# The sample's query projection in four column groups, and gates without halo columns

**Profiler page.** The page is one execution under the profiler, slowest core; times in us unless marked ns, Lnnn a source line. Parts: engine busy times, 40 slices in busy tenths (PEclk is TensorE's granted clock), DMA queues, the critical chain, the costliest instruction groups (busy, mean ns, idle before and its releaser), DMA issues.

```text
span 967.0 us, 19246 instructions; the slowest of 8 cores (958.8 to 967.0 us)
## 1 busy us (share of the span) xinstructions
PE 872.9 (90%) x6811; PEld 496.6 (51%) x6878; DVE 531.6 (55%) x1379; ACT 507.7 (53%) x926; POOL 161.0 (17%) x273
## 2 busy tenths in 40 slices
PE   5589899999999999999999999977778886799998
PEld 2356554455557667666754445533333444444444
DVE  3388842268854433445433768998395979212121
ACT  2487942245558997210047664468989885500000
POOL 2046540012112111122000000013111111110000
PEclk9799999999999999999999999999999998899999
DMA  9979439964126879599642222040000006596544
GB/s 203 287 218 200 145 58 145 162 99 79 24 36 119 142 121 161 105 162 163 111 84 49 44 45 44 2 88 1 1 1 2 1 1 98 120 175 174 148 137 111
DMA packets 28734, 98.31 MB, mean 102 GB/s; under 512 B 7257, under 2 KB 9313, under 8 KB 22881
## 3 DMA queue, kind: packets, MB, share of 16 engines
q0 software_dynamic: 9792, 59.05, 36.9%
q1 hardware_dynamic: 18850, 38.02, 13.4%
HBM read 145.22 MB, written 10.81 MB: 161 GB/s over the span
## 4 chain that ended last, share of the span: by engine, by line
PE 71%; ACT 12%; DMA 7%; DVE 5%; issue 3%; POOL 1%; SPq 0%; ACTq 0%; DVEq 0%; POOLq 0%
PE psum L1043 28%; PE psum L1215 11%; PE psum L902 11%; ACT t L1808 3%; DMA t<-w_kv 3%; ACT t L1810 3%; PE psum L952 3%; DVE t L1487 3%; PE psum L878 3%; PE psum L967 2%; DMA t<-xall 2%; PE psum L969 2%; PE psum L931 2%; DMA t<-t 1%; PE psum L1114 1%
## 5 line engine op out<-in xcount | busy, mean ns | idle before, releaser
L1043 PE MATMUL psum<-t,t 128*128 128x384 bf16 (+1 forms) x1920 | 303.9, 312 | 0.0
L1043 PEld LDWEIGHTS psum<-t,t 128*128 128x128 bf16 x1920 | 180.5, 98 | 101.6 <-issue 17.4
L1808 ACT ACTIVATE t<-psum 128x1024 bf16<-128x1024 f32 x140 | 140.8, 1026 | 46.3 <-PE psum L952 33.4
L1487 DVE TENSOR_SCALAR_CACHE_REDUCE t<-t,t 128x512 bf16<-128x512 f32 (+6 forms) x98 | 151.4, 1545 | 2.9
L902 PE MATMUL psum<-t,t 128*128 128x512 bf16 x560 | 127.7, 379 | 0.8
L1215 PE MATMUL psum<-t,t 128*128 128x512 bf16 x500 | 110.4, 379 | 0.7
L1810 ACT ACTIVATE t<-psum 128x1024 bf16<-128x1024 f32 x72 | 73.5, 1023 | 31.5 <-PE psum L969 31.4
L967 PE MATMUL psum<-t,t 128*128 128x512 bf16 x144 | 56.4, 392 | 34.7 <-DVE t L1503 13.8
L1657 DVE TENSOR_TENSOR t<-psum,t 128x512 f32<-128x512 f32 (+1 forms) x36 | 22.8, 635 | 113.6 <-PE psum L1215 102.5
L902 PEld LDWEIGHTS psum<-t,t 128*128 128x128 bf16 x576 | 54.5, 98 | 59.7
L1215 PEld LDWEIGHTS psum<-t,t 128*128 128x128 bf16 x512 | 49.8, 98 | 59.0
(11 more groups left out here) (211 smaller groups left out, 1158.5 us busy)
## 6 DMA issues: line engine op xcount, KB each, us to landing
t<-w_f POOLq DMA_DIRECT2D x20, 1024.0 KB, 11.1
t<-xall SPq DMA_DIRECT2D x17, 1024.0 KB, 16.9
t<-w_q POOLq DMA_DIRECT2D x4, 2048.0 KB, 17.9
t<-w_out POOLq DMA_DIRECT2D x4, 2048.0 KB, 18.4
t<-xall SPq DMA_DIRECT2D x32, 256.0 KB, 5.3
y_own<-t SPq DMA_DIRECT2D x32, 256.0 KB, 3.7
t<-w_kv POOLq DMA_DIRECT2D x4, 592.0 KB, 23.0
v_own<-t SPq DMA_DIRECT2D x8, 128.0 KB, 4.8
```

Source lines behind the costliest of these rows:

```text
L1043: ins = pe.matmul(ps[bk][:, 0:nn], lhsT=Wf[l % NF][:, kt, sub * 128:(sub + 1) * 128], rhs=xnT_own[:, kt, c0:c0 + nn], start=kt == 0, stop= ...
L1487: chain(v.tensor_scalar(out=jb[:, 0:nk], in0=IS[p][:, 0:nk], scalar1=bis[:, 6:7], scalar2=None, op0=ALU.is_ge, op1=ALU.add, accum_out=bis[ ...
L1808: ac.activation(out=Rh[ORD[i] % 5], in_=PP[i % 2], func=AF.Relu)._wait_ge(s_qk, ORD[i] + 1).then_inc(s_rl, 1)
```

**Old kernel.**

| what | before |
|---|---|
| time, median of three | 968.73 us |
| span of the profiled execution, slowest core | 967.0 us (cores 958.8 to 967.0) |
| TensorE matmul busy | 872.9 us, 90% of the span |
| VectorE, ScalarE, GpSimd busy | 531.6, 507.7, 161.0 us |
| query projection (L902) | 131.9 to 272.5 us; in the chain of waits 11% of the span |
| gate and convolution groups (L1043) | 272.9 to 634.8 us; 28% of the span |
| mean granted TensorE clock, share of full | 0.977 on the slowest core |
| four transposes of a query job in the chain of waits | 0.22 us |

**Task.**

```python
p = split_proj(rmsnorm(x, norm_in) @ w_in)
q = partial_rope(rmsnorm(p["q"].reshape(Bn, T, N_HEADS, HEAD_DIM), g_q), pos, ROPE_DIM)
qi = partial_rope(p["q_idx"].reshape(Bn, T, N_IDX_HEADS, IDX_DIM), pos, IDX_ROPE_DIM)
...
attn = attn_fn(q, k, v, qi, ki, wi)          # top-256 keys by indexer score, then attention
conv, new_buf = short_conv(p["c"] * p["h"], conv_buf, w_conv)
mix = jnp.concatenate([attn * jax.nn.silu(p["z_attn"]),
                       p["b"] * conv * jax.nn.silu(p["z_conv"])], axis=-1)
return x + mix @ w_out, k, v, ki, new_buf
```

**Change tried.** For tile 8 a query job now computes 32 tokens instead of 128, and the 512 weight columns in four groups of 128 (one head each), into PSUM partitions 32q to 32q+31. The eviction, normalisation, rotation and transposes of these four jobs work on 128 columns instead of 512, with the rotation tables of the four positions repeated in each group of 32 rows. Groups of kinds za and bz (gates and B) take 260 instead of 276 columns in the last token chunk.

```diff
+    def f_cols(kind, ch):
+        return 260 if ch == 2 and kind != "hc" else CHW[ch][1]
...
             def q_mm(m):
...
+                if i == 8:
+                    for kt in range(16):
+                        for q in range(4):
+                            ins = pe.matmul(ps[QBANK[m % 4]][32 * q:32 * q + 32, 0:128], lhsT=xnT_own[:, kt, 1024:1056],
+                                            rhs=(WqB if b_ % 2 else WqA)[:, kt, 128 * q:128 * q + 128], start=kt == 0, stop=kt == 15,
+                                            tile_position=(0, 32 * q))
+                    ins.then_inc(s_qmm, 1)
+                    return
...
             def q_transposes(m):
...
-                for j in range(4):
+                for j in range(1 if qjobs[m][1] == 8 else 4):
                     ins = pe.transpose(out=psb[bk][:, j * 128:(j + 1) * 128], in_=kb[js][:, j * 128:(j + 1) * 128],
                                        identity=ident_b)
...
             def unit_mm(u):
                 kind, f, ch = units[u]
-                c0, nn = CHW[ch]
+                c0, nn = CHW[ch][0], f_cols(kind, ch)
...
             # VectorE (normalise and rotate a query job)
+                nb = 1 if i == 8 else 4
...
-                    for h in range(4):
+                    for h in range(nb):
                         ins = v.scalar_tensor_tensor(out=tq[js][:, h * 128:(h + 1) * 128], in0=bank[:, h * 128:(h + 1) * 128],
...
             # ScalarE, q_evict
+                    nb = 1 if i == 8 else 4
+                    for h in range(nb):
                         ins = ac.activation(out=jq[m % 4][:, h * 128:(h + 1) * 128], in_=bank[:, h * 128:(h + 1) * 128],
                                             func=AF.Square, scale=128.0 ** -0.5, accum_out=sm[:, h:h + 1])
...
-                    ac.activation(out=kb[js], in_=bank, func=AF.Copy).then_inc(s_qcp, 1)
+                    w_ = 128 if i == 8 else 512
+                    ac.activation(out=kb[js][:, 0:w_], in_=bank[:, 0:w_], func=AF.Copy).then_inc(s_qcp, 1)
...
-        pos[2048:2052] = PAST + np.arange(4)
+        for q in range(4):
+            pos[2048 + 32 * q:2052 + 32 * q] = PAST + np.arange(4)
```

More of the change, by code:

```diff
@@ L776, in _ @@
                 g.wait_ge(s_qtr, m - NJ + 1)
-                g.tensor_copy(out=kb[js].rearrange("p (h d) -> p h d", h=4)[:, :, 32:128],
-                              in_=tq[js].rearrange("p (h d) -> p h d", h=4)[:, :, 32:128]).then_inc(s_qc, 1)
+                nb = 1 if qjobs[m][1] == 8 else 4
+                g.tensor_copy(out=kb[js][:, 0:128 * nb].rearrange("p (h d) -> p h d", h=nb)[:, :, 32:128],
+                              in_=tq[js][:, 0:128 * nb].rearrange("p (h d) -> p h d", h=nb)[:, :, 32:128]).then_inc(s_qc, 1)
                 if r == 2:
@@ L1292, in q_norm @@
                 sm = sml[:, js, :]
+                nb = 1 if i == 8 else 4
+                w_ = 128 * nb
                 r = m - NI
@@ L1298, in q_norm @@
                 if r >= 0:
-                    qd(v.reciprocal(out=sm[:, 8:12], in_=sm[:, 4:8])._wait_ge(s_qsd, r + 1))
+                    qd(v.reciprocal(out=sm[:, 8:8 + nb], in_=sm[:, 4:4 + nb])._wait_ge(s_qsd, r + 1))
                     if r >= NJ:
@@ L1307, in q_norm @@
                     v.wait_ge(s_qst, r + 1)
-                    src, nh, rh, cT, sT = tq[js], 4, 16, COS32, SIN32
+                    src, nh, rh, cT, sT = tq[js], nb, 16, COS32, SIN32
                 else:
                     v.wait_ge(s_qcp, m + 1)
-                    src, nh, rh, cT, sT = bank, 8, 8, COS16, SIN16
-                x4 = src.rearrange("p (h d) -> p h d", h=nh)[:, :, 0:2 * rh].rearrange("p h (two r) -> p h two r", two=2)
-                o4 = kb[js].rearrange("p (h d) -> p h d", h=nh)[:, :, 0:2 * rh].rearrange("p h (two r) -> p h two r", two=2)
+                    src, nh, rh, cT, sT = bank, 2 * nb, 8, COS16, SIN16
+                x4 = src[:, 0:w_].rearrange("p (h d) -> p h d", h=nh)[:, :, 0:2 * rh].rearrange("p h (two r) -> p h two r", two=2)
+                o4 = kb[js][:, 0:w_].rearrange("p (h d) -> p h d", h=nh)[:, :, 0:2 * rh].rearrange("p h (two r) -> p h two r", two=2)
                 cb = cT[:, tt, :].unsqueeze(1).unsqueeze(1).to_broadcast([128, nh, 2, rh])
                 sb_ = sT[:, tt, :].unsqueeze(1).unsqueeze(1).to_broadcast([128, nh, 2, rh])
-                a4 = rtA[0].rearrange("p (h two r) -> p h two r", h=nh, two=2)
-                b4 = rtB[0].rearrange("p (h two r) -> p h two r", h=nh, two=2)
+                a4 = rtA[0][:, 0:32 * nb].rearrange("p (h two r) -> p h two r", h=nh, two=2)
+                b4 = rtB[0][:, 0:32 * nb].rearrange("p (h two r) -> p h two r", h=nh, two=2)
                 if m == 0:
@@ L1733, in q_evict @@
                     ins.then_inc(s_qsq, 1)
-                    ac.activation(out=sm[:, 4:8], in_=sm[:, 0:4], func=AF.Sqrt, bias=eps_t[:, 0:1])._wait_ge(s_qsq, r + 1).then_inc(s_qsd, 1)
+                    ac.activation(out=sm[:, 4:4 + nb], in_=sm[:, 0:nb], func=AF.Sqrt, bias=eps_t[:, 0:1])._wait_ge(s_qsq, r + 1).then_inc(s_qsd, 1)
                 else:
@@ L1754, in q_evict_T @@
                     dst = (QT_s if c < 2 else QIT_s)[:, h0:h0 + 4, 0:32]
-                    src = psb[bk][:, 0:512].rearrange("p (j t) -> p j t", j=4)[:, :, 0:32]
+                    src = psb[bk][:, 0:128].rearrange("p (j t) -> p j t", j=4)
                 ac.activation(out=dst, in_=src, func=AF.Copy).then_inc(s_qte, 1)
@@ L1839, in unit_act @@
                         ac.activation(out=SZA[:, f, c0:c0 + 256], in_=bk[:, 0:256], func=AF.Silu)
-                        ac.activation(out=SZA_s[:, f, 0:20], in_=bk[:, 256:276], func=AF.Silu).then_inc(s_FA, 1)
+                        ac.activation(out=SZA_s[:, f, 0:4], in_=bk[:, 256:260], func=AF.Silu).then_inc(s_FA, 1)
                     return
```

**Forecast.** The prediction took TensorE to bound the kernel where the change acts. It summed 0.5 us (first two sample jobs after the wait's loss), 3.5 us (last two) and 2.6 us (gates) to 6.6 us: 962 us, range 956 to 968 us.

**After the run.** The kernel now needs 0.82% less time.

The kernel after takes 961.38 us (median of four, 960.0 to 961.88). Its ratio to the kernel before is 0.9918 (95% interval 0.9902 to 0.9934): 7.9 us faster, within 2%; the medians of the runs that count, 968.5 and 961.38 us, differ by 7.1 us. Slow runs, more than 1.5% above the fastest of the same kernel, are left out of every ratio: here two of the four of the kernel before (988.85 and 1004.63 us), and one each at 970.20, 1060.04 and 1059.10 us in the experiments.

The account below looks back on a forecast made before the run.

Parts of the forecast that it names:

- What bounds the stretch: Query projection and gate groups: TensorE sets the pace; one query job of 16 matmuls holds it for 3.45 us.
- What a sample job costs: Four sample jobs of the query projection: 64 matmuls at 29 ns, 1.85 us a job; 7 us saved with fewer transposes.
- What the wait takes back: First indexer scores of the sample: two small transfers land no earlier behind the DMA backlog, losing 3 of 3.5 us.
- The gates: 24 narrow groups of gates and B: 16 of 276 columns fewer in 384 matmuls save 2.6 us.
- The way to a slower kernel: Sample jobs: at 69 ns a narrow matmul, a job takes 4.4 us, 1 us more; with colliding waits, 972 us.

**Why the prediction came near in its time and was wrong in its steps.**

The forecast was 962 us (956 to 968), and 961.38 us was measured. The main cause of the measured gain is that the four sample jobs of the query projection became short, mostly because four column groups run at once: where nothing waited, they took 9.4 us out of the stretch of query jobs, and 1.9 us with the same matmuls issued one group after another. About 4 us of that were given back in a wait for two small transfers and a slower clock behind it, and the narrower gates added 1.6 us. The forecast had every one of these sizes wrong, and the errors nearly cancel; that the time came out so near is in good part luck.

**What bounds the stretch.** The prediction held that TensorE sets the pace of the query projection and of the gate groups. That was right: with the waits taken out (the two loads of gate weights issued later), the query stretch is 9.4 us shorter than before, and with the gates alone changed their stretch is 1.7 us shorter.

**What a sample job costs: the step that failed.** The forecast saw that column groups overlap, but let the issue of instructions set the pace of the 64 narrow matmuls, at 29 ns each: 1.85 us for a job and 7 us of saving in four. That price came from eight matmuls of the full array width that are only 64 columns wide. A job took 1.01 us, 15.8 ns a matmul. That limit was not met: four matmuls, one in each group, start within 10 ns, and the next four 56 ns later, which is also the distance of two transposes of 128 columns. Sixteen rounds of 56 ns and the way out of the last one make the job. The trace of the kernel before had shown the same pattern at 512 columns: its eight matmuls in column groups start as four within 10 ns and four more 0.217 us behind, the distance of two full-width matmuls of 512 columns. A job thus saves 2.4 us, and the four 9.4 us in all. That this is overlap is shown by the same 64 matmuls in the order of one group after another: there a job took 3.06 us, the stretch was only 1.9 us shorter than before, and the kernel's ratio to before was 0.995.

**What the wait takes back.** The forecast said that the first indexer scores would wait for two small transfers whose landing is set by the DMA backlog, and that 3 us would be lost. The mechanism was right: on the slowest core the transfers were issued 2.5 us earlier and landed at 194.88 us, against 194.56 us before, and over the cores the wait grew to 2.8 to 4.3 us. With two loads of gate weights moved out of the backlog the transfers took 4.7 us on the slowest core instead of 16.7 us, the wait was gone and the kernel stood at 0.9876 of before, against 0.9918 with the wait. The same move in the kernel before brought nothing that could be told from zero (0.9993, interval 0.9975 to 1.0011).

**What the forecast did not have: the clock at the wait.** On four of eight cores TensorE's clock fell to half, within the wait or about 1 us behind its end: on the slowest core the granted clock was 0.72 in the 6 us behind the wait, and a job of 3.46 us took 5.14 us. So a core gave back not 3 us but 2.9 to 7.1 us, and about 4.1 us of the kernel's time by the two ratios, whose intervals just touch. That the wait is what lowers the clock is inferred from two things and was not tested by itself: the four cores are those that had waited longest, 3.8 to 4.3 us against 2.8 to 3.6 us, and where the loads were moved and no core waited, the clock stayed at full on all eight cores and the job at this place took 3.45 us.

**The gates.** 2.6 us were forecast, from 16 columns fewer in 384 matmuls, and 1.6 us (0.3 to 2.8) measured with the gates alone (0.9984). By their starts the gate matmuls took 2.2 us less; 0.4 us came back in the sample's transposes between them, so that 1.7 us left the stretch.

**The sum.** By the stretches 9.4 and 1.7 us gained and, by the ratios, 4.1 us given back make 7.0 us; the ratio of the kernel after says 7.9 us (6.4 to 9.5 us), the medians 7.1 us. The forecast made 6.6 us: 2.4 us too little for the jobs, about 1 us too little for what the wait takes back, and 1 us too much for the gates. The way to a slower kernel, a narrow matmul at 69 ns, did not come: that price was read from matmuls four times as wide.

**What to carry to other kernels.**

Where few rows of output are wanted, put several column groups side by side and let the inner loop go over the groups: it is the order of issue that buys the time, 1.01 us against 3.06 us for the same instructions. Price a round of four as one full-width matmul with as many columns, and not each of them as an instruction: 16 rounds of 56 ns here. When an engine is made faster, look in the chain of waits for a deadline that does not move with it, above all a tiny transfer issued behind megabytes that are not needed yet; moving those loads was worth about 4 us after the change and nothing measurable before it. Price a wait of TensorE with the job behind it too: on the slowest core the clock fell about 1 us behind the end of the wait, and the job there lost 1.7 us.

**What the runs showed of the hardware that had not been expected.**

Matmuls of 128 columns in different column groups start 3 to 4 ns apart, four in a round of 56 ns, 15.8 ns a matmul over the whole job. The Trainium skill, in "TensorE: Matmul & The Clock Gate", section "Wait — 56ns, not 53.3ns?", gives about 25 ns as the least distance of two starts. The measurement differs and decides, for matmuls in different column groups.

Within one column group they start 56 ns apart. With one group after another the 64 matmuls still average 48 ns (3.06 us), because at each change of group eight of them start 6 to 50 ns apart: by the count of the starts these are the last four of the old group and the first four of the new one, side by side.

Going into a narrow job and out of it costs about 0.1 us each time: the scores' eight matmuls take 0.32 us up to the start of a narrow job (201.68 to 202.00 us) and 0.23 us up to a full one, and the four transposes behind a narrow job 0.33 us in the chain of waits, against 0.22 us behind a full one. The Trainium skill says in "TensorEngine Tiling (Array Packing)", section "Key Properties", that a change of the tiling mode drains the engine, and the trace agrees.
